# Weighting of the context's keys on ScalarE, later table loads, a moved transpose, and a down projection whose last column block goes tile by tile

## The edit

The weighting of the context's rotated k moves from VectorE (one multiply a tile) to ScalarE (four scaled copies, one a head), with three buffers between the two engines; VectorE's evictions of the transposed context go one tile further ahead; the first k projection is split in two halves around a transpose. The tables of the main tokens are loaded after the fifth context tile has come, and the x tiles behind them, where the x tiles used to wait for the fourth. The transpose of the eighth loop tile goes from after the third gate block to after the fourth. The last column block of the down projection takes every tile in a pass of its own; before, the first three shared one. The declaration of the new semaphore `a_kp` is left out below.

```diff
             sample(1)
         if n == 9:
             steps.append(("ot", 0))
-    tail = {2: [("tr", 9)], 3: [("sc", 9), ("ot", 8)], 4: [("o", 9), ("z", 9)], 6: [("ot", 9)]}
+    tail = {2: [("tr", 9)], 3: [("sc", 9)], 4: [("ot", 8), ("o", 9), ("z", 9)], 6: [("ot", 9)]}
     k = 0
     for fc in range(4):
         for wh in range(3):
...
 UNITS += [(u, c) for u in range(3, 2 * NJ) for c in range(3)]
 UP_BANKS = [0, 1, 2, 3, 6, 7, 4, 5]
 DOWN_GROUPS = [[[0, 1, 2, 3, 4], [5, 6, 7, 8]], [[0, 1, 2], [3, 4, 5], [6, 7, 8]], [[0, 1, 2], [3, 4, 5], [6, 7, 8]],
-               [[0, 1, 2], [3], [4], [5], [6], [7], [8]]]
+               [[0], [1], [2], [3], [4], [5], [6], [7], [8]]]
 
 
 def ot_bank(n):
...
         place(B_F, TOTAL, ("tab", 2080), ("identb", 256), ("stat", 512), ("gns", 256))
         place(B_W, B_F, ("QK", 16384), ("Vw", 16384), ("Uw", 8192), ("G", 6 * 4096))
         place(B_W, B_F, ("WO", 65536))
-        place(B_MT, B_MISC, ("hT0", 28672))
+        place(B_MT, B_MISC, ("hT0", 28672), ("tk0", 2048), ("tk1", 2048), ("tk2", 2048))
         place(A["G"], B_F, ("x0", 8192), ("x1", 8192), ("x2", 8192))
         place(B_MISC, B_W, ("t1", 2048), ("t2", 2048), ("cs", 5120), ("htok", 28672), ("kp", 14336), ("cs0", 3584),
               ("xa0", 4096), ("xa1", 4096), ("dt2", 224))
...
         xa = [V("xa%d" % i, 4096, BF16) for i in range(2)]
         t1 = V("t1", 2048, F32, "p (h d) -> p h d", h=4)
         t2 = V("t2", 2048, F32, "p (h d) -> p h d", h=4)
+        tk = [V("tk%d" % i, 2048, F32, "p (h d) -> p h d", h=4) for i in range(3)]
         mask = [V("mask%d" % i, 2048, F32, "p (a h n) -> p a h n", a=2, h=2) for i in range(2)]
         u = [V("u", 512, BF16, boff=512 * i) for i in range(10)]
         zT = V("zT", 2 * NF * 2, BF16, "p (c n) -> p c n", c=2)
...
                 ins.then_inc(p_tr.h, p_tr.up(idx))
                 release(range(2 * pb, 2 * pb + 4), (v_hT, idx))
 
-            def k_proj(blk, t):
+            def k_proj(blk, t, half=None):
                 bank = (7 * blk + t) % 4
-                w.wait_ge(v_hT, t)
-                claim(2 * bank, 2 * bank + 1)
-                for kc in range(16):
+                if half != 1:
+                    w.wait_ge(v_hT, t)
+                    claim(2 * bank, 2 * bank + 1)
+                for kc in range(16) if half is None else range(8 * half, 8 * half + 8):
                     w.wait_ge(d_wk[blk][kc // 8], "all")
                     ins = e.matmul(PSf(bank), lhsT=hT0[:, kc, t * 128:(t + 1) * 128], rhs=WK[blk][:, kc, :],
                                    start=(kc == 0), stop=(kc == 15))
+                if half == 0:
+                    return
                 ins.then_inc(p_k.h, p_k.up((blk, t)))
                 release((2 * bank, 2 * bank + 1), (v_rot0, (blk, t)))
 
             w.wait_ge(d_ident, "all")
             transpose_x(0)
+            k_proj(0, 0, 0)
             transpose_x(1)
-            for t in range(7):
+            k_proj(0, 0, 1)
+            transpose_x(2)
+            for t in range(1, 7):
                 k_proj(0, t)
                 if t + 2 <= 6:
                     transpose_x(t + 2)
...
                     bank = 2 * (fc % 2) + blk
                     claim(2 * bank, 2 * bank + 1)
                     for t in range(7):
-                        w.wait_ge(v_rot0, (blk, t))
+                        w.wait_ge(a_kp, (blk, t))
                         ins = e.matmul(PSf(bank), lhsT=htok[t][:, fc * 128:(fc + 1) * 128],
                                        rhs=kp[t][:, blk * 512:(blk + 1) * 512], start=(t == 0), stop=(t == 6))
                     ins.then_inc(p_M.h, p_M.up((fc, blk)))
...
         RD = D ** -0.5
 
         def scalar_program(e, w):
-            def norm(idx):
+            def norm_a(idx):
                 dst = xa[idx % 2]
                 w.wait_ge(d_x[idx % 3], idx)
                 if idx >= 9:
...
                 w.wait_own(a_nrm)
                 e.activation(out=stat[:, 2 * idx + 1:2 * idx + 2], in_=stat[:, 2 * idx:2 * idx + 1], func=AF.Sqrt,
                              scale=1.0, bias=EPS).then_inc(a_nrm.h, a_nrm.up(("sd", idx)))
+
+            def norm_b(idx):
+                dst = xa[idx % 2]
                 w.wait_ge(v_nrm, idx)
                 w.wait_own(a_nrm)
                 e.activation(out=dst, in_=xf[idx % 3], func=AF.Copy, scale=stat[:, 2 * idx + 1:2 * idx + 2]).then_inc(
                     a_nrm.h, a_nrm.up(("h", idx)))
 
-            w.wait_ge(d_tab, "all")
-            for t in range(7):
+            def square(t):
                 w.wait_ge(d_ht[t], "all")
                 w.wait_own(a_nrm)
                 e.activation(out=xa[0], in_=htok[t], func=AF.Square, scale=RD,
                              accum_out=stat[:, 2 * t:2 * t + 1]).then_inc(a_nrm.h, a_nrm.up(("ss", t)))
-            for idx in range(7, 11):
-                norm(idx)
+
+            def weigh(blk, t):
+                i = 7 * blk + t
+                w.wait_ge(v_rot0, ("dt", t))
+                w.wait_ge(v_rot0, (blk, t))
+                for h in range(4):
+                    e.activation(out=kp[t][:, blk * 512 + h * 128:blk * 512 + h * 128 + 128], in_=tk[i % 3][:, h, :],
+                                 func=AF.Copy, scale=dt2[:, t, 4 * blk + h:4 * blk + h + 1]).then_inc(
+                        a_kp.h, a_kp.up((blk, t)))
+
+            w.wait_ge(d_tab, "all")
+            square(0)
+            square(1)
+            for t in range(7):
+                if t + 2 < 7:
+                    square(t + 2)
+                weigh(0, t)
+            for t in range(7):
+                if t in (0, 2, 4):
+                    norm_a(7 + t // 2)
+                weigh(1, t)
+                if t in (1, 3, 5):
+                    norm_b(7 + t // 2)
+            norm_a(10)
+            norm_b(10)
             for fc in range(16):
                 w.wait_ge(p_M, (fc, 0))
                 e.activation(out=Mall[:, 0:2, fc * 256:(fc + 1) * 256],
                              in_=PSf(2 * (fc % 2)).rearrange("p (q n) -> p q n", q=2), func=AF.Copy,
                              scale=gT[:, 0, fc:fc + 1]).then_inc(a_M.h, a_M.up(fc))
                 if fc in TA_AFTER_M and TA_AFTER_M[fc] + 2 < 10:
-                    norm(9 + TA_AFTER_M[fc])
+                    norm_a(9 + TA_AFTER_M[fc])
+                    norm_b(9 + TA_AFTER_M[fc])
 
             def deviation(hp, n):
                 b = gns[n % 2]
...
                 w.wait_own(sem)
 
             def rotary0(blk, t):
+                i = 7 * blk + t
                 w.wait_ge(p_k, (blk, t))
-                turn(PSf((7 * blk + t) % 4), cs0[:, t, :], v_rot0)
-                e.tensor_tensor(out=t1, in0=t1, in1=t2, op=ALU.add).then_inc(v_rot0.h, v_rot0.up())
-                w.wait_own(v_rot0)
-                e.tensor_tensor(out=kp[t][:, blk * 512:(blk + 1) * 512].rearrange("p (h d) -> p h d", h=4), in0=t1,
-                                in1=bc(dt2[:, t, 4 * blk:4 * blk + 4], 1, 128), op=ALU.mult).then_inc(
-                    v_rot0.h, v_rot0.up((blk, t)))
+                turn(PSf(i % 4), cs0[:, t, :], v_rot0)
+                if i >= 3:
+                    w.wait_ge(a_kp, ((i - 3) // 7, (i - 3) % 7))
+                e.tensor_tensor(out=tk[i % 3], in0=t1, in1=t2, op=ALU.add).then_inc(v_rot0.h, v_rot0.up((blk, t)))
 
             def weigh(t):
                 ms = stat[:, 2 * t + 1:2 * t + 2]
...
                 e.reciprocal(out=ms, in_=ms).then_inc(v_rot0.h, v_rot0.up())
                 w.wait_own(v_rot0)
                 e.tensor_scalar(out=dt2[:, t, :], in0=dtab[:, t, :], scalar1=ms, scalar2=None, op0=ALU.mult).then_inc(
-                    v_rot0.h, v_rot0.up())
+                    v_rot0.h, v_rot0.up(("dt", t)))
 
             w.wait_ge(d_tab, "all")
             evict_x(0)
             evict_x(1)
+            weigh(0)
+            evict_x(2)
             w.wait_ge(d_cs0, "all")
             for t in range(7):
-                weigh(t)
+                if t + 3 <= 6:
+                    evict_x(t + 3)
                 rotary0(0, t)
-                if t + 2 <= 6:
-                    evict_x(t + 2)
+                if t + 1 <= 6:
+                    weigh(t + 1)
             for t in range(7):
                 rotary0(1, t)
                 if t in (1, 3, 5):
...
 
             e.dma_start(out=tab, in_=tab_in).then_inc(d_tab.h, d_tab.up("all", 16))
             e.dma_start(out=cs0, in_=cs_in[0:7].rearrange("t p c -> p t c")).then_inc(d_cs0.h, d_cs0.up("all", 16))
+            w.wait_ge(d_ht[4], "all")
             e.dma_start(out=cst[:, 0, :], in_=cs_in[16]).then_inc(d_cs.h, d_cs.up(None, 16))
             e.dma_start(out=cst[:, 1:10, :], in_=cs_in[7:16].rearrange("t p c -> p t c")).then_inc(
                 d_cs.h, d_cs.up("all", 16))
-            w.wait_ge(d_ht[3], "all")
             for idx in range(7, 17):
                 load_x(idx)
```

(6 more changed lines are left out.)

## The program it belongs to

```python
h = rmsnorm(x, g_pre_mix)
proj = jnp.einsum('bld,dn->bln', h, w_in)
u_pool, q, k, v, g_ret, g_a, g_r = jnp.split(proj, ...)
a = pool_mix(pool_ext, pos, w_pool, pool_scale)
q = rotary(q, pos)
k = rotary(k, pos) * (DK ** -0.5)
o, R = retention(q, k, v, ret_state)
...
r = silu(g_ret) * o
m = sigmoid(g_a) * a + sigmoid(g_r) * r
x1 = x + rmsnorm(einsum('bld,de->ble', m, w_out), g_post_mix)
h2 = rmsnorm(x1, g_pre_ffn)
up = einsum('bld,df->blf', h2, w_up)
c = causal_dwconv(concat([conv_buf, up]), conv_w, conv_b)
f = einsum('blf,fd->bld', gelu(c[..., D_FF:]) * c[..., :D_FF], w_down)
y = x1 + rmsnorm(f, g_post_ffn)
```

## Where the time went without the edit

| | |
|---|---|
| time, fastest of three runs, us | 2214.66 |
| median and highest of the three, us | 2402.27, 2588.3 |
| profiled execution, us | 2216.86 |
| its span on the slowest core (core 3), us | 2215.0 |
| spans of the eight cores, us | 2205.6 to 2215.0 |
| mean granted TensorE clock, each core | 0.994 to 0.997 |
| TensorE busy | 2137.0 us, 96% |
| VectorE busy | 930.4 us, 42% |
| ScalarE busy | 820.0 us, 37% |
| moved by DMA | 241.78 MB, mean 109 GB/s |

### One profiled run, no edit

How to read it: one execution, slowest core, us unless ns; L and a number is a source line. 1 busy time by engine, 2 the same in 40 slices (tenths; PEclk the granted TensorE clock), 3 DMA queues, 4 the chain that set the end, 5 groups by cost and what they waited for, 6 DMA issues and landing times.

```text
span 2215.0 us, 34022 instructions; the slowest of 8 cores (2205.6 to 2215.0 us)
## 1 busy us (share of the span) xinstructions
PE 2137.0 (96%) x12816; PEld 1205.8 (54%) x12816; DVE 930.4 (42%) x1702; ACT 820.0 (37%) x1632; POOL 106.1 (5%) x204
## 2 busy tenths in 40 slices
PE   4999999999999999999999999999999999999995
PEld 2456565556565656564445555555555555444442
DVE  4755533543364336432545455555455452000023
ACT  3354521542255125413445555555555552100010
POOL 1000010001000000100000000000000001101000
PEclk9999999999999999999999999999999999999998
DMA  9846282437434644566345343333334346917459
GB/s 181 188 128 144 73 149 50 125 82 129 80 114 86 102 84 124 90 108 142 140 137 113 58 77 60 74 65 70 70 64 75 60 76 129 168 45 133 86 181 303
DMA packets 82652, 241.78 MB, mean 109 GB/s; under 512 B 7598, under 2 KB 45610, under 8 KB 68650
## 3 DMA queue, kind: packets, MB, share of 16 engines
q0 software_dynamic: 28800, 133.95, 35.5%
q1 hardware_dynamic: 51100, 96.22, 13.5%
q10 hardware_dynamic: 2592, 9.44, 1.2%
HBM read 327.63 MB, written 46.35 MB: 169 GB/s over the span
## 4 chain that ended last, share of the span: by engine, by line
PE 89%; DMA 5%; DVE 3%; ACT 1%; issue 1%; DVEq 0%; POOL 0%; ACTq 0%; SPq 0%; POOLq 0%
PE ps L668 31%; PE ps L603 17%; PE ps L684 13%; PE ps L646 6%; PE ps L475 6%; PE ps L466 5%; PE ps L484 3%; DMA arena<-x1d 1%; PE ps L449 1%; DMA arena<-wk 1%; DMA y_main<-arena 1%; PE ps L427 1%; DMA arena<-xall 1%; PE ps L617 1%; PE ps L494 1%
## 5 line engine op out<-in xcount | busy, mean ns | idle before, releaser
L668 PE MATMUL ps<-arena 128*128 128x384 bf16 (+1 forms) x4224 | 689.4, 325 | 2.5 <-DVE arena L1118 2.5
L668 PEld LDWEIGHTS ps<-arena 128*128 128x128 bf16 x4224 | 409.4, 97 | 282.0 <-issue 4.5
L603 PE MATMUL ps<-arena 128*128 128x384 bf16 (+1 forms) x2304 | 380.3, 326 | 0.0
L684 PE MATMUL ps<-arena 128*128 128x512 bf16 x1584 | 342.2, 379 | 0.4 <-DVE arena L1206 0.4
L603 PEld LDWEIGHTS ps<-arena 128*128 128x128 bf16 x2304 | 224.5, 98 | 147.1
L684 PEld LDWEIGHTS ps<-arena 128*128 128x128 bf16 x1584 | 154.9, 98 | 187.4 <-issue 0.8
L1160 DVE SCALAR_TENSOR_TENSOR arena<-arena 128x1184 f32<-128x1184 f32 x88 | 127.7, 1452 | 263.4 <-ACT arena L878 260.3
L805 ACT ACTIVATE arena<-ps 128x386 f32<-128x386 f32 x144 | 70.0, 492 | 270.0 <-PE ps L603 231.2
L475 PE MATMUL ps<-arena 128*128 128x512 bf16 x640 | 149.2, 379 | 0.0
L466 PE MATMUL ps<-arena 128*128 128x512 bf16 x640 | 144.7, 379 | 0.0
L646 PE MATMUL ps<-arena 128*128 128x512 bf16 (+1 forms) x640 | 139.7, 379 | 0.8 <-DVE arena L1104 0.8
(11 more groups left out here) (145 smaller groups left out, 2015.6 us busy)
## 6 DMA issues: line engine op xcount, KB each, us to landing
arena<-wup POOLq DMA_DIRECT2D x44, 1024.0 KB, 7.9
arena<-wg POOLq DMA_DIRECT2D x48, 512.0 KB, 10.8
arena<-wdn POOLq DMA_DIRECT2D x44, 512.0 KB, 8.7
arena<-xall SPq DMA_DIRECT2D x17, 1024.0 KB, 8.8
arena<-sr SPq DMA_DIRECT2D x64, 256.0 KB, 3.4
nr_s<-arena SPq DMA_DIRECT2D x64, 256.0 KB, 2.2
x1d<-arena SPq DMA_DIRECT2D x9, 1024.0 KB, 4.3
arena<-x1d SPq DMA_DIRECT2D x9, 1024.0 KB, 12.2
```

The lines of the kernel that those rows point to most:

```text
L603: ins = e.matmul(ps[:, bank * 512:bank * 512 + c1 - c0], lhsT=G[i % 6][:, kc, :], rhs=hT[:, kc, 126 + c0:126 + c1], start=(kc == 0), stop= ...
L668: ins = e.matmul(ps[:, bank * 512:bank * 512 + c1 - c0], lhsT=wb[:, kc, hf * 128:(hf + 1) * 128], rhs=h2T[:, kc, c0:c1], start=(kc == 0), ...
L684: ins = e.matmul(PSf(bank), lhsT=actT[:, kc, 128 * t:128 * t + 128], rhs=DS[down_slot(pc)][:, kc % 4, :], start=(kc == 0), stop=(kc == NJ ...
```

## On the chip

The kernel needs nearly the same time, 0.45% less.

The change made the kernel faster by half a per cent: the ratio of its time to the time before is 0.9955, with a 95% interval from 0.9939 to 0.9972. The kernel after took 2203.97 and 2204.61 us, the kernel before beside it 2213.72 to 2215.86 us. Runs in which the cores of a die had a lower clock and took longer are left out of every comparison in this document. The profiled execution spans 2203.1 us on its slowest core, which is core 0 now; before it was core 3 with 2215.0.

The account below looks back on a forecast made before the run. The prediction took TensorE to bound the span, with only its idle time to be won: 2215 less 10 (end), 4 (seams) and 3 (start) gives 2198 us, range 2187 to 2211.

Parts of the forecast that it names:

- The end: Behind TensorE's last matmul: transfers start late as three tiles finish together; tile by tile gains 10 us of possible 13.
- the ring's pace of 8.8 us a tile: Last column block: transfers take 70 us for eight steps, 8.8 us each, so they keep pace with TensorE's 9.5 us.
- a thin margin: Last column block: a pace of 8.8 us leaves the transfers little slack against 9.5, so 10 us of 13 expected.
- The seams: Four places where the transpose waits 6.4 us for masked scores: a gate block hides that, pooling claims the bank sooner; 4 us.
- The start: Kernel start: less VectorE work, earlier evictions and later tables outweigh ScalarE's longer chain and later x loads; 3 us net gain.
- the right danger: Strongest way to slower: ScalarE waits for late x, TensorE stalls on banks, the end stays bound by transfers; 2224 us.

## Afterwards

### Why the prediction was right, and which of its terms was not

The main cause of the gain is the end: what is left behind TensorE's last matmul fell from 22.3 to 8.5 us on the slowest core. With the last column block of the down projection taken tile by tile, and nothing else changed, the kernel took 2202.6 to 2204.2 us against 2215.4 to 2218.1 before, a ratio of 0.994; with the whole change it took 2204.0 to 2204.6, a ratio of 0.9955. What else was changed adds nothing on balance: one part gains some 5 us and another loses as much or more.

- The end, forecast at 10 us of a possible 13: 13.8 us on the slowest core. The step was right, that the transfers behind the last block start late and so end late. Before, VectorE's final multiply of the first tile came at 2139.3 us where it now comes at 2123.7. From there a ring went round: x1 and the earlier columns of the result (x1d, fgd) loaded into two and three buffers, the final multiply, the store, the next load; 22.3 us were left behind TensorE. Started earlier, that ring keeps pace with TensorE's 9.5 us a tile: VectorE's evictions wait for ScalarE's square behind TensorE's matmuls, and 8.5 us are left. One reading was off: the ring's pace of 8.8 us a tile takes in the first three tiles, 5.7 us apart; from the third on it was 9.8 us, so from there on the ring could make up nothing of its late start. The forecast held back 3 us for a thin margin. With the whole change that was not needed, since VectorE waited 1.9 us for loads in the last block; with the last block alone changed it waited 7.3 us and two of eight cores kept over 10 us, so the margin is thin indeed. A part of the 13.8 is the choice of cores: the slowest core of before had the longest end of the eight. On the median of the cores the end fell by 11.2 us, from 19.8 to 8.5, near the 10 of the forecast.
- The seams, forecast at 4 us: 5.7 us on the slowest core, from the first q projection to the end of the last down matmul. In four places a transpose waited for masked scores in the PSUM bank that it shares with them, and a gate block more before it was to hide that. The step was right. With the transpose moved and nothing else, TensorE's 6.4 us of waiting for the masked scores went and 1.3 us at the pooling matmul came, as forecast in kind; that stretch became 5.7 us shorter on the median of the cores, from 2037.7 to 2032.0 us.
- The start, forecast at a gain of 3 us: a loss of 7.6 us. This is the step that failed, by its sign. The forecast had VectorE's shorter list and fewer early bytes outweigh a longer chain and later x loads. The first part came true: TensorE's waits for VectorE at the k projections fell from 5.6 to 1.4 us, and its long row of k projections began 9 us sooner, 4 of which had been won at the second transpose by a context tile that came sooner. Then TensorE stood 13.1 us for the first normalised x tile. The x load had been put right behind a table load of 576 KB that takes 41 us in that stretch, and it landed 44 us after its issue, at 82 us; before, it landed at 53.
- That it was the table was tested from both sides. With the tables back at the start, x landed at 55 us and that wait was gone, though ScalarE's scaling stayed in place; with the tables behind all x loads, x landed at 51 us, still waiting for the fifth context tile, and the wait was gone as well. The second of these took 2196.0 to 2196.3 us. So the table ahead of x costs 8 us of the 2204, and neither the scaling on ScalarE nor the wait for one context tile more causes that stop.
- The forecast named the right danger, a late x load with ScalarE's work behind it, but as the way to a slower kernel, and put 3 us of gain into the sum. The row to look at was the table's own: before, it took 43 us from issue to landing, at the start, where nobody waited for it. TensorE's transpose of the first x tile came 48 us after that tile's issue (37.7 and 86.2 us before). If the table took as long in its new place, x could hardly be in time behind it.
- Freeing VectorE was worth less than its waits said. With the tables behind all x loads the k projections began 8 us sooner than before, at 18.2 us instead of 26.4 on the median core, but the products of the context only 2.5 us sooner, at 90.8 instead of 93.3. The early begin is the first projection's own, whose first half now stands ahead of the second transpose, which before waited 9.6 us for its context tile. On core 0 TensorE stood 12.9 us for k's weights in that run, 8.0 of them after the first projection had begun, where before it stood 2.1 in all. Waits on an engine and on context tiles were traded for a wait on the weights. Nor did the later tables take much from the 25.4 us on context loads: these fell to 12.7, but with the tables back at the start they were 13.9.

The sum was 2198 us, with 10, 4 and 3 us of gain. Measured on the slowest core it was 13.8, 5.7 and a loss of 7.6; on the median of the cores 11.2, 6.2 and a loss of 6.9. With the first two terms as forecast and the start as measured the sum would be 2208.6 us, still in the range of 2187 to 2211. So the time lies in the range by two terms that were right in kind and by the range's width; that it came within 6 us of the sum is in part luck, since both right terms were sized too low on the slowest core and so made up for some of the third.

What stays open is how much the scaling on ScalarE, the earlier evictions and the split of the first k projection are worth by themselves; none of them was run alone.

### What to carry to other kernels

Where the last stage of a kernel ends in a ring of load, compute and store whose pace is near that of the engine that feeds it, the time behind the last matmul is set by when the ring starts: finish the first tile as early as possible, even if tiles could share a pass. Before a load is moved later, read how long it takes from issue to landing in the stretch it is moved to, and what stands behind it in the same queue: a slow table that nobody waits for at the start holds up everything behind it later. And when an engine's waits are taken away, look for the load that would be next to bind.

### What the runs showed of the hardware that was not expected

The same table load of 576 KB took 42.4 to 44.1 us from issue to landing on the eight cores at the start of the kernel before and 39.9 to 43.6 us at 37 us into the kernel after. Both times the DMA engines of core 0 were busy with a share of 0.97 to 1.05 in every ten us from 10 to 80 us. With the tables behind all x loads, issued at 118.7 us, it took 6.2 to 10.3 us. There too the engines were busy on core 0, 0.79 of 118 to 122 us and 0.93 of 122 to 126, but almost all of it with the queue of SyncE; at 36 to 90 us of the kernel after, the queue of GpSimd, which loads the weights, took 67.5% of the engines' time and that of SyncE 22.9%. So the busy share alone does not tell how long a load will take; what differs in these rows is whose loads stood beside it. From 36 to 90 us 1280 packets of 512 B to 2 KB went in the kernel after and none with the tables behind x, where x's 1 MB took 14.4 us beside the same weights; that its small packets make the table slow there is an argument and not tested. The x tile of 1 MB behind it was held up at its issue too: that one instruction took 10.51 us on SyncE, as the timeline of SyncE shows for the kernel after, where it took 0.33 before.

```profile
36.98 0.33 SPq L1391 DMA_DIRECT2D arena<-cs  x1
37.37 0.56 SPq L1392 DMA_DIRECT2D arena<-cs  x1
37.98 10.51 SPq L1386 DMA_DIRECT2D arena<-xs  x1
```

The Trainium skill (DMA: Bandwidth & Descriptors, Queues, rings and completion order) says that on each DMA engine the descriptors of a ring are consumed in ring order. The trace agrees: x landed 44.1 us after its issue and 3.7 us after the table ahead of it, and 14.4 us after its issue without the table.

The stop cost more than its 13.1 us. These are windows of core 0 of the kernel after (busy us and count of each engine, then granted TensorE clock, DMA share, GB/s):

```profile
75.00:80.00 5.00, 0.81 (x4) 0.20 (x2) 0.00 (x0) 0.00 (x0) 0.00 (x0) 1.00 0.96 240
80.00:89.00 9.00, 0.10 (x2) 0.13 (x3) 3.92 (x9) 6.59 (x13) 0.00 (x0) 0.52 0.55 179
89.00:99.00 10.00, 9.95 (x47) 5.09 (x48) 6.87 (x12) 9.73 (x20) 0.00 (x0) 0.75 0.44 142
99.00:106.00 7.00, 6.67 (x43) 3.38 (x43) 4.50 (x7) 6.50 (x13) 1.05 (x2) 1.00 0.76 178
```

TensorE had stood since 75.8 us; the granted clock was 1.00, its 2.4 GHz, up to 80 us, 0.52 in the rest of the stop, near its 1.2 GHz, and 0.75 in the ten us after it. The transposes behind the stop took 1.87 us where their like took 1.06, and the two k tiles behind them 8.75 where they took 7.07 before: about 2.5 us on top of the stop.
